# Prompt attention: transposing by an fp32 product with a diagonal of reciprocals in place of scaling, then transposing

**Profiler page.** The page is one execution under the profiler, slowest core; times in us unless marked ns, Lnnn a source line. Parts: engine busy times, 40 slices in busy tenths (PEclk is TensorE's granted clock), DMA queues, the critical chain, the costliest instruction groups (busy, mean ns, idle before and its releaser), DMA issues.

```text
span 1696.3 us, 31036 instructions
## 1 busy us (share of the span) xinstructions
PE 1565.1 (92%) x12182; PEld 1489.8 (88%) x12182; DVE 704.8 (42%) x1211; ACT 648.9 (38%) x1051; POOL 742.9 (44%) x415
## 2 busy tenths in 40 slices
PE   7999888699999999999988995877999999999998
PEld 6999876599999999999987673766999999999998
DVE  4154254226344344122422774767454434432224
ACT  4233554214443443222633341545244344332234
POOL 3645550014444444444336265565334444444443
PEclk9999879779999999999988796999999999999999
DMA  4222331212232323333234012111222232233333
GB/s 163 90 88 68 112 120 66 89 45 80 94 91 87 98 87 93 95 106 102 75 92 134 26 51 69 46 47 43 63 86 88 87 99 87 87 99 99 99 92 121
DMA packets 52837, 146.90 MB, mean 87 GB/s; under 512 B 5485, under 2 KB 18057, under 8 KB 52250
## 3 DMA queue, kind: packets, MB, share of 16 engines
q1 hardware_dynamic: 51386, 139.27, 26.0%
q10 hardware_dynamic: 1376, 6.62, 1.0%
HBM read 139.11 MB, written 6.76 MB: 86 GB/s over the span
## 4 chain that ended last, share of the span: by engine, by line
PE 79%; DVE 9%; ACT 3%; POOL 3%; issue 2%; DMA 2%; SPq 1%; DVEq 0%; ACTq 0%; POOLq 0%
PE PS L630 66%; PE PS L715 2%; DVE act_lo L1505 2%; PE PS L995 2%; PE PS L694 1%; PE PS L703 1%; PE PS L973 1%; PE PS L646 1%; PE PS L1031 1%; DVE pC L1532 1%; DVE xC L1524 1%; DMA biasC<-scratch_rows 1%; POOL q_loC L599 1%; POOL sq L612 1%; DMA w_raw<-in_w 1%
## 5 line engine op out<-in xcount | busy, mean ns | idle before, releaser
L476 POOL TENSOR_TENSOR w_lo<-w_raw,w_hi 128x1024 fp32r<-128x1024 f32 x217 | 534.4, 2463 | 860.3 <-ACT w_hi L1145 860.3
L630 PE MATMUL PS<-act_hi,w_hi 128*128 128x260 f32 x2592 | 743.8, 287 | 25.2 <-DVE act_lo L1505 11.9
L630 PE MATMUL PS<-act_lo,w_hi 128*128 128x260 f32 x2592 | 738.3, 285 | 0.0
L630 PE MATMUL PS<-act_hi,w_lo 128*128 128x260 f32 x2592 | 737.5, 285 | 0.0
L630 PEld LDWEIGHTS PS<-act_hi,w_hi 128*128 128x128 f32 x2592 | 494.1, 191 | 34.8 <-issue 21.8
L1145 ACT ACTIVATE w_hi<-w_raw 128x1024 fp32r<-128x1024 f32 x217 | 230.0, 1060 | 762.9 <-PE PS L630 753.5
L630 PEld LDWEIGHTS PS<-act_hi,w_lo 128*128 128x128 f32 x2592 | 494.9, 191 | 0.0
L630 PEld LDWEIGHTS PS<-act_lo,w_hi 128*128 128x128 f32 x2592 | 494.6, 191 | 0.3
L630 PE MATMUL PS<-h_hi,w_lo 128*128 128x260 f32 x704 | 199.1, 283 | 0.0
L630 PE MATMUL PS<-h_hi,w_hi 128*128 128x260 f32 x704 | 198.8, 282 | 0.0
L630 PE MATMUL PS<-h_lo,w_hi 128*128 128x260 f32 x704 | 198.7, 282 | 0.0
(11 more groups left out here) (310 smaller groups left out, 1859.5 us busy)
## 6 DMA issues: line engine op xcount, KB each, us to landing
w_raw<-in_w SPq DMA_DIRECT2D x217, 512.0 KB, 3.5
kcA<-in_cache_k SPq DMA_DIRECT2D x8, 512.0 KB, 5.1
biasC<-scratch_rows SPq DMA_DIRECT2D x16, 256.0 KB
vcA<-in_cache_v SPq DMA_DIRECT2D x6, 512.0 KB, 5.3
x<-in_xT SPq DMA_DIRECT2D x4, 520.0 KB, 5.9
out_y<-x SPq DMA_DIRECT2D x8, 260.0 KB, 4.2
biasA<-scratch_rows SPq DMA_DIRECT2D x8, 256.0 KB
kcC<-in_pool_k SPq DMA_DIRECT2D x16, 128.0 KB, 2.5
```

Of the source, the lines that this page charges most:

```text
L476: pool.tensor_tensor(w_lo[:, s, :], w_raw[:, s, :], w_hi[:, s, :].bitcast(F32), ALU.subtract).then_inc(S("w_lo"), 1)
L630: mm = pe.matmul(PS[:, 2 * place + half, 0:HALF], w[:, s, j * P:(j + 1) * P], r[:, c, cols], start=first and n == 0 and i == 0, stop=last ...
```

**Old kernel.**

| | before |
|---|---|
| median of the runs | 1696.55 us |
| span of the profiled execution | 1696.3 us |
| TensorE matmul busy | 1565.1 us (92%) |
| VectorE busy | 704.8 us (42%) |
| ScalarE busy | 648.9 us (38%) |
| GpSimd busy | 742.9 us (44%) |
| 228 to 282 us (most of the first layer's attention) | TensorE 45.65, VectorE 34.26 of 54.00 us |
| 1056 to 1193 us (the second layer's) | TensorE 106.37, VectorE 95.42, ScalarE 68.46, GpSimd 79.02 of 137.00 us |

**Task.**

```
s = jnp.where(valid[..., None], s, -jnp.inf)
lse = jax.nn.logsumexp(s, axis=2)
p = jnp.exp(s - lse[:, :, None, :]).reshape(bx, t, k, n_kv, grp)
o = jnp.einsum('btkng,btknd->btngd', p.astype(vg.dtype), vg).reshape(bx, t, h, d)
```

**Change tried.** The exponentials are no longer scaled. VectorE multiplies the identity by the reciprocals, row by row, into a 128 x 128 diagonal (two of them, laid into the tile `nrs` that holds row scales outside the attention). TensorE multiplies each block of exponentials, as the stationary operand, by that diagonal, which transposes and scales it at once. The diagonal's write waits for the product that read it two units earlier, and two waits are added before the attentions, for the last use of `nrs`.

```diff
+        diag = nrs[:, 0:2 * P].rearrange("p (i q) -> p i q", i=2)
...
                     for kb in range(qb + 1):
-                        mm = pe.transpose(PS[:, 2 + i % 2, kb * P:(kb + 1) * P],
-                                          ps[:, i % 2, kb * P:(kb + 1) * P], ident)
+                        mm = pe.matmul(PS[:, 2 + i % 2, kb * P:(kb + 1) * P],
+                                       ps[:, i % 2, kb * P:(kb + 1) * P], diag[:, i % 2, :], start=True, stop=True)
                     mm.then_inc(S("t_t"), 1)
...
                 def scale(i):
-                    W = P * (units[i][2] + 1)
+                    dve.wait_ge(S("t_t"), base + i + 1)
                     dve.wait_ge(S("t_e"), base + i + 3)
                     dve.reciprocal(stat[:, i % 2, 2:3], stat[:, i % 2, 1:2]).then_inc(S("t_r"), 1)
                     dve.wait_ge(S("t_r"), base + i + 1)
-                    dve.tensor_scalar(ps[:, i % 2, 0:W], ps[:, i % 2, 0:W], stat[:, i % 2, 2:3], None,
+                    dve.tensor_scalar(diag[:, i % 2, :], ident, stat[:, i % 2, 2:3], None,
                                       ALU.mult).then_inc(S("t_n"), 1)
...
             dve.wait_ge(S("b_gt"), 4)
+            dve.wait_ge(S("y_rs"), 17)
...
+            dve.wait_ge(S("y_rs"), 17 + 7)
             attention(PAIRS_C, BASE_C, xC, pC, statC, bias_c, sample_c)
```

**Estimate beforehand.** No engine was taken as full; a ring of two units through TensorE and VectorE bounds the attention. Each turn grows by 0.3 and shrinks by 0.1 us; 48 turns add about 10 us: 1706 us, range 1697 to 1717.

**Outcome.** Run time went up by 0.55%.

| | before | after |
|---|---|---|
| median | 1694.09 us (9 runs) | 1704.41 us (9 runs) |
| lowest to highest | 1691.38 to 1696.91 | 1699.15 to 1708.77 |
| ratio | | 1.0055, 95% interval 1.0038 to 1.0073 |
| span of the profiled execution (its time) | 1696.3 (1698.13) | 1701.1 (1702.88) |

The kernel became slower by 10.3 us in the medians. The two profiled executions lie only 4.8 us apart: that of before took 1698.13 us, more than any of its nine runs, and that of after 1702.88 us, less than the median of its own. So the times are taken from the runs and the mechanism from the profiles.

The account below looks back on a forecast made before the run.

Parts of the forecast that it names:

- VectorE's shorter step: VectorE's scaling in both attentions, now 128 wide for every unit: 0.1 us a unit saved, 10 us over 96 units.
- The price of a record: TensorE's second load and matmul for each block: about 0.12 us a block, about 29 us for 240 blocks in both layers.
- such a delay: VectorE's 128-wide scaling, second layer: took 0.76 us, thought delayed by GpSimd's work, which stays, so little more is saved.
- The new waits: Waits on the row scales: come after work that is long done; no cost in time was given.
- its even half: Ring of two units: each turn grows by 0.3 us and shrinks by 0.1 us; 48 turns for 96 units, about 10 us.
- each turn of two units: Ring between TensorE and VectorE in the attention: 48 turns, each 0.3 us longer and 0.1 us shorter, about 10 us.
- stretches that hide some: Attention stretches that wait for GpSimd or bias loads: hide some of the added TensorE work; no size given.
- other bound: TensorE sets the pace alone: the kernel would lose near 20 us.
- The way to the other side: VectorE sets the pace, added products fit TensorE's 31.5 idle us, 10 us of shorter scaling come through: 1687 us; faster 0.12.

**Why the prediction was right.**

The forecast was 1706 us (1697 to 1717), about 10 us more than the kernel before; 1704.41 us was measured against 1694.09 us, 10.3 us more (ratio 1.0055, 1.0038 to 1.0073).

**The main cause: TensorE takes two load and matmul records for a block where the transposition took one, and this stands on the path of the attention.** The trace of the kernel after has 320 records for the 160 blocks of the second layer's attention, where that of before has 160. With the product alone put in, against the identity and with VectorE scaling as before, the kernel took 1710.17 us against 1696.10 us, 14.1 us more. With every block simply transposed twice, and no fp32 product at all, it took 1709.20 us. The two agree within what the runs resolve (3 to 4 us), so it is the number of records that costs. VectorE's shorter step gives about 4 us of the 14.1 us back, which leaves the 10.3 us measured.

**The price of a record was right.** From four loads of the product with V the prediction took 0.12 us a block, 29 us over 240 blocks; eight loads of the new product in a row gave 0.11 us from one to the next, and the busy time of the transposition grew by 28.7 us, from 48.7 to 77.4 us. The Trainium skill, "FP8 and Floating Point Precision", section "TensorE Precision Notes", says that a true fp32 product takes four passes through the array. The trace shows two records a block, and no run here shows what passes happen within one.

**That VectorE's shorter step gives little back was right.** The prediction took 0.1 us a unit, 10 us in sum, and counted half of it. Over the two attentions the scaling went from 71.6 to 61.9 us of busy time, 9.7 us less. With VectorE writing the diagonal but TensorE transposing as before, the kernel gained only 2.3 us (1693.83 against 1696.10 us, ratio 0.9988, 0.9969 to 1.0007), which does not stand clear of zero. That VectorE's step is on the path is shown by leaving it out: without 71.6 us of scaling the kernel took 1668.04 us against 1696.03 us, 0.39 us for each us of VectorE's. At that share 9.7 us are worth about 4 us (an estimate).

**Why the narrow step saved so little in the second layer.** In the timeline of the kernel after, the diagonal's write, always 128 wide, took 0.29 us by itself, and 1.33 us where GpSimd's mask addition of 1.28 us had begun 0.03 us earlier: it ended 0.08 us after GpSimd. Its mean in the second layer was 777 ns. The bias step on VectorE releases that GpSimd instruction and is followed by the scaling, so the two meet: they overlap in 51 of the second layer's 64 units, in none of the first layer's, which has no such addition and where the mean was 380 ns. The prediction supposed such a delay from a 128-wide scaling that took 0.76 us. No run took GpSimd's work away, so the delay is shown by these times alone. The Trainium skill, "SBUF — State Buffer", section "SBUF: two separate sides", says that VectorE, in instructions that use both of its port pairs, and GpSimd share one pair under an exclusive lock, which the one that starts first holds for its whole instruction. The trace agrees, with a write that ends just behind GpSimd's instruction; which ports it used is not seen there.

**The new waits cost nothing that can be seen, as forecast:** the run with the diagonal, the waits on the row scales and the old transposition was not slower than before.

**The sum came out right in total, but its even half is partly luck.** The prediction let each turn of two units in flight grow by the added time of one unit, 0.3 us, and shrink by 0.1 us. The added records did cost about half of the time that they added: 14.1 us of 28.5 us with VectorE's scaling in place, and 14.7 us of 28.2 us without any scaling. But the layers differ. In the profiles with the product alone the first layer's attention got 6.4 us longer for 10.2 us of added busy time, the second's 5.9 us for 18.3 us (one profile is good to about 2 us there). With the whole change in the first layer alone the kernel lost 5.8 us (ratio 1.0036, 1.0020 to 1.0051) of the 10.3 us, from a third of the units; an even share, 3.4 us, lies at the edge of that interval. The rest of the added time in the second layer went two ways. About 7 us went into time in which TensorE had been idle, as the prediction's stretches that hide some would have it. Another 5.4 us did not add to TensorE's busy time, mostly because its unchanged work got shorter while the granted clock was 0.94 in place of 0.90: the product with V took 47.0 us in place of 49.6, the scores 47.8 us in place of 49.9. This the prediction did not have. So the half is a mean over two layers that paid about 63% and 32%, and not what every turn of two units pays. How much of TensorE's idle time in the second layer is due to GpSimd was not tried.

The prediction's other bound, near 20 us if TensorE set the pace alone, is its 29 us less the whole 10 us of VectorE's step. If TensorE alone set the pace, that step would be worth nothing, and the bound would be 29 us.

**The way to the other side** was that VectorE sets the pace and the added records fit into TensorE's idle time, for 1687 us. TensorE's idle time before the transposition did fall, from 31.5 to 19.9 us in the second layer, so part of them did fit. But neither condition held as a whole: the added records alone cost 14.1 us, and the shorter VectorE step alone gained 2.3 us.

**What to carry to other kernels.**

Folding a scaling into a transposition by a real fp32 product is no free ride: count the records per block of an existing fp32 product in the trace, and price the second one with the interval between loads, not with the mean duration of one. Then ask, stage by stage, how much of the added work the engine's idle time takes up: here an added microsecond of TensorE's work cost about 0.6 us in the stage in which TensorE was busy for 84% of the time and about 0.3 us in the one with 76%. A forecast by one share for all stages can be right in the sum only. Narrowing an instruction saves little where it runs beside another engine's instruction that delays it: 0.29 us by itself became 1.33 us here.

**What the runs showed of the hardware.**

A transposition and one record of the fp32 product had the same matmul time, 273 and 275 ns in the median, and only the load differed, 140 and 192 ns. Two transpositions in place of one cost 13.1 us, and the two records of a product 14.1 us; the 1 us between them is less than the intervals resolve.

Added TensorE work made the engine's other work faster here. In the second layer's attention the product with V and the scores took 49.6 to 50.7 and 49.5 to 49.9 us in three kernels with one record a block, at a granted clock of 0.90, and 46.6 to 47.5 and 47.7 to 47.8 us in three kernels with two, at 0.94 to 0.95. Real fp32 products and additional transpositions did this alike.

A step that left VectorE's work 71.6 us shorter gained 28.0 us, twice what the doubled TensorE records cost, although TensorE was busy for 92% of the whole span. In the two attentions it was busy for 84% and 76%, and there the wait for VectorE's step counted.
